# A hybrid gMLP and gated-linear-attention layer on 8 cores: four head-group outputs transposed by DMA instead of TensorE in the start-up stage, with weight loads and projections reordered around them

## What was changed

`bo` of tiles 0 to 3 goes to four buffers (`xr[0]`, `aoT`, `hb`, `vb`), and the four TensorE transposes with their PSUM banks are gone. SyncE transposes the four by DMA, in the order 2, 0, 1, 3, once `ag1` has landed and `xn` of tile 4 has been asked for. The four bng products (`take_boT`) move behind `take_hT(G)`. What overwrites a `bo` buffer waits for its transpose: `load_xr(0)`, `square_x(G)`, `gated_a(G-1)`, `copy_v(0, G)`. The 512 KB of `w_s` are loaded by GpSimd's queue between `au1` and `ag0`, instead of by SyncE's once `bg1` had landed. `v0` is loaded in two halves, and TensorE multiplies the first half for tiles 0 and 1 before `hT` of tile 3; five filler multiplications go. `av0` and `av1` of tile 1 run ahead of `au1` of tile 0; `constant_part` moves behind `au0` and `au1` of tile 1; `hT` of tile 4 moves between `ag0` and `ag1` of tile 2.

```diff
     for t in range(G):
-        uses += [("bg0", t)] + ([("boT", t - 2)] if t > 1 else []) + [("bg1", t)]
+        uses += [("bg0", t), ("bg1", t)]
...
+    bo_ = [(half(xr[0], 0, 1024), flat(aoT), hb[:, :], vb[:, :])[t] if t < G else bo[:, :] for t in range(ntiles)]
...
@@ sp_program
-        sy.wait_ge(ld_w["bg1"], 16)
-        sy.dma_start(out=flat(wTf), in_=w_s[:, :]).then_inc(ld_wT, 16)
         sy.wait_ge(s_Q, 2)
         sy.wait_ge(s_wTb, 1)
         sy.wait_ge(ld_w["ag1"], 16)
         load_xn(G)
+        sy.wait_ge(s_bo, G)
+        for t in (2, 0, 1, 3):
+            sy.dma_start_transpose(out=boT_[t], in_=bo_[t]).then_inc(ld_boT_first[t], 16)
         sy.wait_ge(ld_wo[1], 16)
         sy.dma_start(out=pgB[:, :], in_=post_g.partition_broadcast(128)).then_inc(ld_pgB, 16)
+        sy.wait_ge(ld_boT_first[0], 16)
         load_xr(0)
...
@@ pe_program
+        def v0_chunks(t, chunks):
+            te.wait_ge(s_hT, t + 1)
+            if t == 0:
+                te.wait_ge(ld_v0_rest if chunks[0] else ld_w["v0"], 16)
+            pt = pb[place["v0", t][0]] if chunks[0] else claim("v0", t)
+            for c in chunks:
+                ins = te.matmul(pt[:, :], lhsT=hTs[t][:, c, :], rhs=wi["v0"][:, c, :], start=(c == 0), stop=(c == 7))
+            if chunks[-1] == 7:
+                ins.then_inc(done("v0", t), 1)
...
-                        te.wait_ge(s_boT, max(t + 1, G))
+                        te.wait_ge(s_boT, t + 1)
...
         gate(1)
+        v0_chunks(0, range(0, 4))
+        v0_chunks(1, range(0, 4))
         transposed_h(3)
-        keep_running(5)
-        by_token("v0", 0)
+        v0_chunks(0, range(4, 8))
+        v0_chunks(1, range(4, 8))
         low_rank(2)
-        by_token("v0", 1)
+        v0_chunks(2, range(0, 8))
         gate(2)
         low_rank(3)
-        by_token("v0", 2)
+        v0_chunks(3, range(0, 8))
         gate(3)
-        by_token("v0", 3)
...
         for t in range(G):
             by_token("bg0", t)
-            if t > 1:
-                transposed_bo(t - 2)
             by_token("bg1", t)
             attend(t)
         by_token("av0", 0)
-        transposed_bo(G - 2)
         by_token("av1", 0)
         by_feature("au0", 0)
-        transposed_bo(G - 1)
-        constant_part(0)
-        by_feature("au1", 0)
-        constant_part(1)
         by_token("av0", 1)
         by_token("av1", 1)
+        by_feature("au1", 0)
         for t in range(1, G):
             by_feature("au0", t)
+            if t == 1:
+                constant_part(0)
             by_feature("au1", t)
+            if t == 1:
+                constant_part(1)
             spatial(t - 1)
             if t + 1 < G:
                 by_token("av0", t + 1)
                 by_token("av1", t + 1)
-            else:
+            by_feature("ag0", t - 1)
+            if t + 1 == G:
                 transposed_h(G)
-            by_feature("ag0", t - 1)
             by_feature("ag1", t - 1)
...
@@ act_program
             if t == 2:
+                se.wait_ge(ld_boT_first[2], 16)
                 square_x(G)
...
+        se.wait_ge(ld_boT_first[3], 16)
         copy_v(0, G)
...
@@ dve_program
         take_hT(G)
+        take_boT(0)
+        take_boT(1)
         gate_sum(G - 1, 0)
         sum_decays(G)
+        take_boT(2)
+        take_boT(3)
         ve.wait_ge(ld_pgB, 16)
         mean_y_halves(0)
...
@@ pool_program
-        load_weights(("v0",))
+        load_v0(0, ld_w["v0"])
+        load_v0(4, ld_v0_rest)
...
-        load_weights(("au1", "ag0", "ag1"))
+        load_weights(("au1",))
+        ge.dma_start(out=flat(wTf), in_=w_s[:, :]).then_inc(ld_wT, 16)
+        load_weights(("ag0", "ag1"))
...
-        ge.wait_ge(ld_wT, 16)
-        ge.tensor_tensor(out=wTf[:, :, :], in0=wTf[:, :, :], in1=tril, op=ALU.mult).then_inc(s_wTf, 1)
         ge.wait_ge(s_St, 4 * G)
...
         root_v(0)
+        ge.wait_ge(ld_wT, 16)
+        ge.tensor_tensor(out=wTf[:, :, :], in0=wTf[:, :, :], in1=tril, op=ALU.mult).then_inc(s_wTf, 1)
...
         gated_u(G - 1)
+        ge.wait_ge(ld_boT_first[1], 16)
         gated_a(G - 1)
```

More of the change, by code:

```diff
@@ L58, in list_of_uses @@
     uses = []
-    uses += [("Bs", 0), ("hT", 0), ("Bs", 1), ("lr", 0), ("hT", 1), ("gl", 0), ("lr", 1), ("hT", 2), ("gl", 1), ("hT", 3)]
-    uses += [("v0", 0), ("lr", 2), ("v0", 1), ("gl", 2), ("lr", 3), ("v0", 2), ("gl", 3), ("v0", 3)]
+    uses += [("Bs", 0), ("hT", 0), ("Bs", 1), ("lr", 0), ("hT", 1), ("gl", 0), ("lr", 1), ("hT", 2), ("gl", 1), ("v0", 0), ("v0", 1), ("hT", 3)]
+    uses += [("lr", 2), ("v0", 2), ("gl", 2), ("lr", 3), ("v0", 3), ("gl", 3)]
     uses += [("q", 0), ("q", 1), ("q", 2), ("q", 3), ("k", 0), ("k", 1), ("kdT", 0), ("sc", 0), ("k", 2), ("v1", 0), ("kdT", 1), ("sc", 1),
@@ L63, in list_of_uses @@
     for t in range(G):
-        uses += [("bg0", t)] + ([("boT", t - 2)] if t > 1 else []) + [("bg1", t)]
+        uses += [("bg0", t), ("bg1", t)]
         uses += [("o0", t), ("o1", t)] if t in (0, 2) else []
         uses += [("kv0", t), ("kv1", t)]
-    uses += [("av0", 0), ("boT", G - 2), ("av1", 0), ("au0", 0), ("boT", G - 1), ("Q", 0), ("au1", 0), ("Q", 1)]
-    uses += [("av0", 1), ("av1", 1)]
+    uses += [("av0", 0), ("av1", 0), ("au0", 0), ("av0", 1), ("av1", 1), ("au1", 0)]
     for t in range(1, G):
-        uses += [("au0", t), ("au1", t), ("sp0", t - 1), ("sp1", t - 1)]
-        uses += [("av0", t + 1), ("av1", t + 1)] if t + 1 < G else [("hT", G)]
-        uses += [("ag0", t - 1), ("ag1", t - 1)]
+        uses += [("au0", t), ("Q", 0), ("au1", t), ("Q", 1)] if t == 1 else [("au0", t), ("au1", t)]
+        uses += [("sp0", t - 1), ("sp1", t - 1)]
+        uses += [("av0", t + 1), ("av1", t + 1)] if t + 1 < G else []
+        uses += [("ag0", t - 1)] + ([("hT", G)] if t + 1 == G else []) + [("ag1", t - 1)]
     uses += [("lr", G), ("sp0", G - 1), ("sp1", G - 1), ("ag0", G - 1), ("ag1", G - 1), ("gl", G), ("v0", G)]
@@ L214, in build_nc @@
     ld_w = {k: sem("ld_w_" + k) for (k, c0, n) in WBLOCKS}
+    ld_v0_rest = sem("ld_w_v0_chunks_4_to_7")
     ld_wo = [sem(f"ld_wo{i}") for i in range(2)]
+    ld_boT_first = [sem(f"boT_transposed_{i}") for i in range(G)]
     ld_hT, ld_boT, ld_kd = sem("hT_transposed"), sem("boT_transposed"), sem("kd_transposed")
@@ L716, in norm_v, with gelu_u @@
             se.activation(out=vn[:, :], in_=vg[:, :], func=AF.Identity, scale=stat[:, 11:12], bias=stat[:, 12:13]).then_inc(s_vn, 1)
-        def gelu_u(t):
-            for hh in range(2):
+        def gelu_u(t, halves=(0, 1)):
+            for hh in halves:
                 pt = filled(se, f"au{hh}", t)
@@ L785, in act_program @@
         log_decay(1)
+        copy_v(0, 0)
+        copy_v(0, 1)
         copy_lr(2)
-        copy_v(0, 0)
         decays_q(0)
@@ L790, in act_program @@
         log_decay(2)
-        copy_v(0, 1)
         decays_k(0)
@@ L816, in act_program @@
         gelu_v(0)
-        gelu_u(0)
+        gelu_u(0, (0,))
         norm_v(0)
         gelu_v(1)
+        gelu_u(0, (1,))
         for t in range(1, G):
@@ L944, in normed_o @@
             for h in range(4):
-                ins = ve.scalar_tensor_tensor(out=bo[:, h * 256:(h + 1) * 256], in0=o_of(t, h), scalar=stat[:, 24 + h:25 + h],
+                ins = ve.scalar_tensor_tensor(out=bo_[t][:, h * 256:(h + 1) * 256], in0=o_of(t, h), scalar=stat[:, 24 + h:25 + h],
                                               in1=sgB_[t][:, h * 256:(h + 1) * 256], op0=ALU.mult, op1=ALU.mult)
@@ L949, in take_boT @@
         def take_boT(t):
-            if G <= t < ntiles - 1:
-                ve.wait_ge(ld_boT, 16 * (t - G + 1))
+            if t < ntiles - 1:
+                if t < G:
+                    ve.wait_ge(ld_boT_first[t], 16)
+                else:
+                    ve.wait_ge(ld_boT, 16 * (t - G + 1))
                 pbtb = boT_[t]
@@ L1057, in dve_program @@
             mean_o(t)
-            if t > 0:
-                take_boT(t - 1)
             normed_o(t)
         stats_v(0)
-        take_boT(G - 1)
+        stats_v(1)
         ve.wait_ge(s_Bs, 2)
@@ L1065, in dve_program @@
         add_constant_part(1)
-        stats_v(1)
+        ve.wait_ge(s_Q, 2)
         for t in range(1, G):
@@ L1155, in load_weights, with load_v0 @@
                                  max_dma_last_dim=8192).then_inc(ld_w[k], 16)
+        def load_v0(c0, landed):
+            a = 8 * offset["v0"] + 512 * c0
+            ge.dma_start(out=wi["v0"][:, c0:c0 + 4, :].rearrange("p c n -> p (c n)"), in_=w_in[:, a:a + 2048]).then_inc(landed, 16)
         def load_x(t):
```

## The program it belongs to

```python
h = rmsnorm(x, pre_g)                                   # x: (8, 2048, 1024)
z = h @ w_in                                            # 1024 x 6160
a_u, a_v, a_gate, b_q, b_k, b_v, b_gate, b_lr = split(z)
# A: gated unit over chunks of 128 positions, 8 channel groups of 128
vn    = layernorm(gelu(a_v), ln_g, ln_b)
sp    = tril(w_s) @ vn + b_s
a_out = gelu(a_u) * sp * silu(a_gate)
# B: gated linear attention, 4 heads, dk = 128, dv = 256, chunks of 64
log_a = log_sigmoid(b_lr @ w_a2 + b_a2) / 16
o     = gla_chunked(b_q, b_k, b_v, log_a)               # S = diag(a) S + k v^T, o = q S
b_out = rmsnorm_per_head(o, b_norm_g) * silu(b_gate)
y   = concat(a_out, b_out) @ w_out                      # 2048 x 1024
out = x + rmsnorm(y, post_g)
```

## The kernel as it stood

| what | value |
|---|---|
| time of three runs | 526.72 us median (525.10 to 528.13) |
| the profiled execution | 526.1 us, span of its slowest core 524.6 us |
| spans of the 8 cores | 522.6 to 524.6 us, mean granted clock 0.997 to 1.000 |
| TensorE busy | 503.7 us (96% of the span) |
| VectorE / ScalarE / GpSimd busy | 283.4 / 295.5 / 254.6 us |
| chain that ended last | TensorE 93%, DMA 3%, other 4% |
| DMA busy share, 40 slices of 13.1 us | 8999999996433233... |
| `hT` of tile 4 on TensorE | at 114.73 us after 0.71 us idle, released by VectorE's `hb` |
| DMA moved from 93 to 121 us | 4.40 MB, mean 157 GB/s |
| `xn` of tile 4, 512 KB, issued 94.06 us | 10.7 us to landing; `xn` loads over the whole run: median 4.8 us |
| a DMA transpose of `bo` in the steady part | 3.0 us to landing |

### One profiled run, no edit

One profiled execution on the slowest core, in us unless ns is written; L12 is line 12 of the kernel. 1 busy time (PEld: TensorE's weight loads), 2 busy tenths in 40 slices (PEclk: granted clock), 3 DMA queues, 4 the chain that ended last, 5 costly groups with the idle time before them and its releaser, 6 DMA issues.

```text
span 524.6 us, 13517 instructions; the slowest of 8 cores (522.6 to 524.6 us)
## 1 busy us (share of the span) xinstructions
PE 503.7 (96%) x5064; PEld 341.2 (65%) x5113; DVE 283.4 (54%) x582; ACT 295.5 (56%) x581; POOL 254.6 (49%) x262
## 2 busy tenths in 40 slices
PE   3899998999999999999999999999999999999995
PEld 1596566786456676584767658476765847676672
DVE  4656485442344456474665647466564746646363
ACT  4664763675523656557465655646565564656461
POOL 5790252358442636546363654636365463636441
PEclk9999999999999999999999999999999999999999
DMA  8999999996433233221333332223343222313011
GB/s 203 161 163 164 183 169 168 187 156 166 111 112 132 61 62 107 66 89 34 75 90 61 105 68 75 53 65 94 61 103 70 76 51 63 98 21 102 11 42 40
DMA packets 41361, 51.39 MB, mean 98 GB/s; under 512 B 30481, under 2 KB 30609, under 8 KB 41298
## 3 DMA queue, kind: packets, MB, share of 16 engines
q1 hardware_dynamic: 36114, 31.73, 23.1%
q0 software_dynamic: 4896, 18.38, 21.3%
q10 hardware_dynamic: 288, 0.41, 0.2%
HBM read 51.73 MB, written 8.39 MB: 115 GB/s over the span
## 4 chain that ended last, share of the span: by engine, by line
PE 93%; DMA 3%; issue 1%; POOL 1%; ACT 1%; DVE 0%; another core or an unknown queue 0%; POOLq 0%; ACTq 0%; DVEq 0%
PE pb L383 32%; PE pb L372 31%; PE po L488 20%; DMA wi_v<-w_in 3%; PE pb L431 2%; PE pb L463 1%; PE po L452 1%; PE po L447 1%; PE pb L418 1%; PE pb L505 1%; PE pb L500 1%; PE pb L396 1%; PE pb L404 1%; PE pb L471 0%; PE pb L513 0%
## 5 line engine op out<-in xcount | busy, mean ns | idle before, releaser
L383 PE MATMUL pb<-hT,wi_au 128*128 128x128 bf16 x1024 | 59.9, 219 | 1.9 <-DMA wi_au<-w_in 1.9
L383 PEld LDWEIGHTS pb<-hT,wi_au 128*128 128x128 bf16 x1024 | 58.0, 98 | 3.5 <-issue 2.7
L383 PE MATMUL pb<-hT,wi_ag 128*128 128x128 bf16 x1024 | 59.9, 219 | 0.0
L383 PEld LDWEIGHTS pb<-hT,wi_ag 128*128 128x128 bf16 x1024 | 58.4, 98 | 0.7
L372 PE MATMUL pb<-wi_av,hT 128*128 128x512 bf16 x253 | 57.4, 379 | 0.2
L372 PE MATMUL pb<-wi_v,hT 128*128 128x512 bf16 x241 | 55.5, 379 | 1.8 <-DMA wi_v<-w_in 1.1
L372 PE MATMUL pb<-wi_bg,hT 128*128 128x512 bf16 x241 | 55.3, 379 | 0.8
L1210 POOL TENSOR_TENSOR xr<-xr,t 128x1024 f32<-128x1024 f32 x15 | 35.2, 2348 | 38.1 <-DVE t L1010 38.1
L1173 POOL TENSOR_TENSOR edk<-cs 128x256 f32<-128x256 f32 (+1 forms) x44 | 41.1, 965 | 24.0 <-DVE cs L899 24.0
L1196 POOL TENSOR_TENSOR usg<-usg,t 128x1024 f32<-128x1024 f32 x13 | 30.6, 2357 | 33.8 <-DVE t L974 33.8
L974 DVE SCALAR_TENSOR_TENSOR t<-pb,cst,Qsb 128x128 f32<-128x128 f32 x120 | 32.4, 344 | 24.9 <-POOL xr L1210 17.8
(11 more groups left out here) (200 smaller groups left out, 956.0 us busy)
## 6 DMA issues: line engine op xcount, KB each, us to landing
xr<-x SPq DMA_DIRECT2D x16, 512.0 KB, 3.7
out<-xr SPq DMA_DIRECT2D x15, 512.0 KB, 2.6
xn<-x SPq DMA_DIRECT2D x12, 512.0 KB, 4.8
wreg<-w_out POOLq DMA_DIRECT2D x2, 2048.0 KB, 36.1
wi_v<-w_in POOLq DMA_DIRECT2D x2, 1024.0 KB, 19.2
wi_bg<-w_in POOLq DMA_DIRECT2D x2, 1024.0 KB, 30.9
wi_av<-w_in POOLq DMA_DIRECT2D x2, 1024.0 KB, 42.1
wi_au<-w_in POOLq DMA_DIRECT2D x2, 1024.0 KB, 51.0
```

What stands on the lines that cost most here:

```text
L383: ins = te.matmul(pt[:, j * 128:(j + 1) * 128], lhsT=wi[what][:, c, j * 128:(j + 1) * 128], rhs=hT[:, c, :], start=(c == 0), stop=(c == 7))
```

## Measured

Run time went up by 3.2%.

The changed kernel took 542.80 us (median), the kernel before 527.42 us beside it. The ratio is 1.032, 95% interval 1.0297 to 1.0342. The change makes the kernel 3% slower, outside the forecast range. The profiled span is 541.9 us against 524.6 us, 17.3 us more, and TensorE is busy for 510.2 us of it (94%).

A forecast was written before the change was run, and what follows sets the result against it. Bound: TensorE, busy for 96% of the span, and in the first 125 us also the full DMA queues, whichever comes last. Sum -2.9 - 0.5 + 1.2, about -2.2 us, giving 524.6 us, range 522.3 to 529.5.

The forecast's parts named there:

- The work that goes: On TensorE, four transposes of bo at 0.45 us each go, making 1.8 us of the 5.1 us by TensorE's own account.
- the wait for `au1`: TensorE's 1.92 us wait should vanish: tile 1's av work stands ahead of it and w_s no longer lands before it.
- the bound by `ag1`: ag1 still lands near 94.1 us, so at its first ag1 product TensorE can be ahead by 2.9 us at most.
- some 1.4 us at the start: At TensorE's start, half-products fill the 1.10 us wait for v0; with the fillers that is about 1.4 us.
- The load that the transposes put on the queues: Beside w_out's last 4 MB, four 0.25 MB transposes delay w_out by 3 to 4 us; output(0) gives back about 1 us.
- The way to the other side: Transposes crawl beside w_out; square and hT of tile 4 wait until it is in: about 531 us; slower at 0.20.

## Looking back

### Why the prediction was wrong: the bytes of the transposes were counted, not their packets

The forecast was 2.2 us less than before; the kernel became 3.2% slower (542.80 against 527.42 us).

**Main cause.** The four DMA transposes of `bo` are issued while the last weights, `w_out`, still load, and the first took 27.7 us to land, against 6.3 us with `w_out` held back. It reads `bo` of tile 2 from `hb`, which ScalarE's square of tile 4 overwrites, so the square, VectorE's scaling behind it and `hT` of tile 4 had to wait, and TensorE stood still for 12.4 us. With the transposes put back on TensorE and all else of the change kept, the kernel took 524.51 against 526.38 us, 0.4% less than before. So all of the loss hangs on the DMA transposes and what moved with them. Added alone to the kernel before, they made it 2.1% slower.

**Where the 17.3 us are, from the two timelines.** TensorE came to tile 4's `hT` at 112.6 us with `ag0` of tile 2 (1.8 us) already done, against 114.7 us without it before: 3.9 us ahead. Then came the 12.4 us of waiting. The work up to output(0) took 9.3 us instead of the 7.0 us that the kernel with TensorE's transposes needs for the same instructions, 2.3 us more, mostly at the lower clock. Between output(0) and output(1) 3.7 us were lost to a second wait, and output(1) itself took 2.9 us more at the lower clock. -3.9 + 12.4 + 2.3 + 3.7 + 2.9 = 17.4 us. The terms are good to some 0.2 us, as a record is missing at the start of output(0) before (31 of 32).

**The work that goes, the wait for `au1` and the bound by `ag1`: right, but for one term.** The forecast took four transposes of 0.45 us, the 1.92 us wait and some 1.4 us at the start off TensorE's account, 5.1 us, and held that `ag1`, which lands no earlier, leaves 2.9 us of it. TensorE's first `ag` group began 3.2 us earlier (92.00 instead of 95.21 us), and `ag1` was in by 93.57 us. The transposes and the wait for `au1` went. The 1.4 us did not come: TensorE waited 0.38 us for `q` and began its products 0.3 us earlier than before (27.82 instead of 28.10 us), and it waited 0.34 us more for `bg1`. That the total of 3.2 us lies near the 2.9 us is partly luck: what TensorE saved was 3.2 us and not 5.1 us, and it never waited for `ag1`.

**The load that the transposes put on the queues: the step that failed.** I priced them by bytes, 1 MB at 6 us per MB, so that `w_out` would land 3 to 4 us later and about 1 us be lost in output(0), 1.2 us in the sum. (By the forecast's own times, `w_out` in at 123.2 to 124.2 us and needed near 123.8 us, even that would have been at most 0.4 us.) It is the other way about. `w_out` was hardly delayed: it landed at 121.2 us, against 120.1 us before. The transposes were. The trace counts a quarter-megabyte transpose as 1,024 packets of 256 B, and the queues took turns packet by packet, 243 against 243 in 6 us, where one of `w_out` carries 4 KB. Some 8.5 us passed first with tile 4's `xn`, which stood ahead in SyncE's queue. At 40 packets a microsecond the 1,024 would then have needed 25 us, an estimate from these counts. `w_out` ended before that, and the first transpose landed 0.5 us after it. With `w_out` cut into packets of half the size the counts were 506 and 501. The first transpose then landed 22.4 us after its issue, 5.6 us ahead of `w_out`, and TensorE's wait was 5.7 us (the kernel took 535.09 against 524.43 us); with full packets on the same chip it was 27.2 us to landing and a wait of 10.5 us. The Trainium skill, "DMA: Bandwidth & Descriptors", section "Queues, rings and completion order", says that each engine "round-robins between the queue rows it has work for, at *packet* granularity". The trace agrees on the turns. That page of the Trainium skill puts a packet at typically about 9 to 17 descriptors; here each 256 B of a transpose was counted, and served, as a packet of its own.

**The way to the other side: named, and taken too lightly.** The prediction described this very course, a square of tile 4 that waits for a transpose crawling beside `w_out`, gave it a chance of 0.20 for a slower kernel and 531 us. The profile before already spoke for it: 512 KB of `xn`, 128 packets of 4 KB, took 10.7 us beside the same load against 4.8 us otherwise, and the packets of a transpose are far more in number. Those 531 us were too low by 12 us. The prediction left out the clock, which fell to 0.50 (1.2 GHz) in the 12.4 us wait and stayed there until near 130 us. And it left out the second wait.

**The second wait.** VectorE multiplies each `boT` by the gains of the norm. The products of tiles 0 and 1, which this change moved behind `hT` of tile 4, took 5.8 us and ran ahead of the gate sum of tile 3. From there the delay goes through two GpSimd products and the decay differences to the root of y of tile 0 and to output(1). With the gate sum between the two products the wait fell from 3.62 to 2.07 us, so the order on VectorE is 1.5 us of it. For most of the rest the traces have a source: GpSimd's decay differences, behind which the root of y stands, took 4.55 us instead of 2.78 us. The 1.8 us were lost in the two of the four that ran beside VectorE's products of tiles 2 and 3, which the change put there too. No run moves those two products alone, so this part is read from the traces and not shown by a run. With `bo` of tile 2 in a buffer of its own the first wait vanished and the kernel took 533.07 against 526.38 us; VectorE then stood 6.6 us before tile 0's transpose and TensorE 7.14 us before output(1). A buffer alone does not make it good.

### What to carry to other kernels

A transfer made of small packets is not priced by its bytes when another queue is full: count its packets and those ahead of it in its own queue, divide by the packets per microsecond that the busy queue shows, and take that as its landing time, or the end of the other load where that comes first. Before a transfer is put behind a long load, look up everything that waits for its landing, above all an overwritten buffer that stands early in some engine's order; here such a wait cost TensorE its length, then the lower clock after it. The other edits of this change were sound and hid behind the one that was not, so a mixed change is worth timing in its parts.

### What the runs showed of the hardware

- Two DMA queues that both had work enough were served packet for packet, with packets of unlike size: 243 and 243 with 4 KB against 256 B, 506 and 501 with 2 KB against 256 B, in 6 us each. That it would hold so exactly I had not expected. Once the large load ran out the small packets went at 922 in a microsecond.
- The issue of a DMA transpose is itself held up when its queue is behind: 19.44 us on SyncE beside `w_out`, 1.3 to 2.2 us without it. Loads that SyncE had to issue next had to wait with it: `pgB` went out at 122.87 us, 1.7 us after `w_out` had landed, and 0.1 us after it in the kernel before.
- Weights can arrive several microseconds earlier in another run: `ag1` had landed by 90.3 us in one, on another chip, and by 94.1 us in the profile before, with the same order of loads up to there. Waits whose one end is a landing shift with it (10.54 and 12.38 us for the same wait), so parts were compared by their ratio to the kernel before on the same chip, which may not take out all of it.
- VectorE and GpSimd slowed each other at these instructions: a decay difference took 0.6 us on GpSimd by itself and 1.4 to 1.6 us beside VectorE's products of `boT`. One such product took 3.30 us beside GpSimd's product for `aoT`, and 1.23 us in a run in which GpSimd was idle.
- After a TensorE wait of 3.62 us the granted clock was 0.50 for the next 6 us and output(1) cost 2.9 us more; after a wait of 1.49 us in another run output(1) ran at full clock (7.07 us).
